# Opening of a hybrid layer: clears in 32-bit words, the recurrence's rates placed earlier, two gelus placed ahead of a pair's exponentials

**Profiler page.** How to read it: one execution, slowest core, us unless ns; L and a number is a source line. 1 busy time by engine, 2 the same in 40 slices (tenths; PEclk the granted TensorE clock), 3 DMA queues, 4 the chain that set the end, 5 groups by cost and what they waited for, 6 DMA issues and landing times.

```text
span 1142.4 us, 18752 instructions; the slowest of 8 cores (1135.7 to 1142.4 us)
## 1 busy us (share of the span) xinstructions
PE 998.1 (87%) x6016; PEld 485.7 (43%) x6016; DVE 657.3 (58%) x988; ACT 526.1 (46%) x755; POOL 149.8 (13%) x278
## 2 busy tenths in 40 slices
PE   1717749998987988999999999999999999999995
PEld 1314224463442444446444444446434444554442
DVE  6588774633778446665587456745684463422136
ACT  3446544245545645226766453246665342321124
POOL 7110222120110121011000210000000110100011
PEclk9856859999999999999999999999999999999998
DMA  9997699999996553977895747936444549454431
GB/s 199 192 185 149 92 133 233 220 206 221 200 174 158 178 184 87 282 223 160 220 235 148 243 139 195 294 98 217 147 120 121 180 160 296 148 184 148 130 102 74
DMA packets 75839, 202.07 MB, mean 177 GB/s; under 512 B 24416, under 2 KB 26592, under 8 KB 75744
## 3 DMA queue, kind: packets, MB, share of 16 engines
q1 hardware_dynamic: 63216, 159.21, 43.6%
q0 software_dynamic: 11952, 40.80, 24.4%
q10 hardware_dynamic: 576, 0.85, 0.4%
HBM read 203.62 MB, written 43.78 MB: 217 GB/s over the span
## 4 chain that ended last, share of the span: by engine, by line
PE 64%; DVE 11%; issue 11%; ACT 10%; DMA 2%; POOL 1%; DVEq 0%; ACTq 0%; SPq 0%; POOLq 0%
PE ps L854 34%; PE ps L1036 6%; PE ps L1046 6%; PE ps L1074 4%; PE ps L1009 4%; PE ps L1021 3%; DVE lcx L1440 3%; PE ps L861 2%; ACT L1088 2%; DMA x_res<-x 2%; PE ps L1058 1%; ACT hm L1088 1%; ACT hm L1178 1%; DVE hid L1576 1%; ACT L1173 1%
## 5 line engine op out<-in xcount | busy, mean ns | idle before, releaser
L854 PE MATMUL ps<-h,slot 128*128 128x512 bf16 x1216 | 273.8, 383 | 0.2
L854 PE MATMUL ps<-hm,slot 128*128 128x512 bf16 x896 | 221.5, 398 | 7.6 <-ACT hm L1088 3.9
L854 PEld LDWEIGHTS ps<-h,slot 128*128 128x128 bf16 x1216 | 119.0, 99 | 145.6 <-issue 8.1
L1576 DVE TENSOR_TENSOR hid<-ftmp,ps 128x512 bf16<-128x512 f32 x88 | 59.4, 684 | 153.1 <-ACT ftmp L1088 90.1
L854 PEld LDWEIGHTS ps<-hm,slot 128*128 128x128 bf16 x896 | 90.0, 102 | 122.4 <-issue 28.3
L1088 ACT ACTIVATE hid<-ps,hcol 128x512 f32<-128x512 f32 x58 | 39.6, 686 | 116.7 <-PE ps L854 116.6
L1036 PE MATMUL ps<-slot,hid 128*128 128x512 bf16 x384 | 87.2, 383 | 3.9 <-DVE hid L1576 2.2
L1088 ACT ACTIVATE ftmp<-ps 128x512 f32<-128x512 f32 x88 | 51.4, 596 | 66.0 <-PE ps L854 53.4
L1440 DVE SCALAR_TENSOR_TENSOR lcx<-a2r,colp_sb,lcx 128x512 f32<-128x512 bf16 (+1 forms) x96 | 72.1, 751 | 10.7 <-DVE lcx L1437 0.5
L753 POOL DMA_DIRECT2D slot<-wall x64 | 35.9, 564 | 284.1 <-PE ps L854 211.1
L1046 PE MATMUL ps<-slot,hid 128*128 128x512 bf16 x320 | 72.0, 379 | 0.0
(11 more groups left out here) (205 smaller groups left out, 1386.4 us busy)
## 6 DMA issues: line engine op xcount, KB each, us to landing
slot<-w_bf SPq DMA_DIRECT2D x185, 512.0 KB, 5.2
slot<-wall POOLq DMA_DIRECT2D x63, 512.0 KB, 14.4
w_bf<-slot SPq DMA_DIRECT2D x52, 512.0 KB, 10.5
x_res<-x SPq DMA_DIRECT2D x16, 512.0 KB, 11.5
out<-x_res SPq DMA_DIRECT2D x15, 512.0 KB, 10.0
w_bf<-wall POOLq DMA_DIRECT2D x11, 512.0 KB, 20.9
stmp<-x SPq DMA_DIRECT2D x10, 512.0 KB, 5.8
gB<-gains SPq DMA_DIRECT2D x8, 512.0 KB, 11.9
```

What stands on the lines that cost most here:

```text
L854: mm = e.matmul(bank, lhsT=w[:, c0 + k * step:c0 + k * step + 128], rhs=rhs(k), start=(k == 0), stop=(k == kt - 1))
L1576: e.tensor_tensor(out=blk(hid, i), in0=F(i % 2), in1=bank_of(("fu", b, i)), op=ALU.mult).then_inc(drained_by(("fu", b, i)), 1)
```

**Old kernel.**

| what | value |
|---|---|
| median of three runs | 1142.43 us |
| profiled execution's own time | 1143.97 us |
| its span, slowest core (0) | 1142.4 us |
| spans of the eight cores | 1135.7 to 1142.4 us |
| TensorE busy | 998.1 us, 87% |
| VectorE, ScalarE, GpSimd busy | 58%, 46%, 13% |
| TensorE busy, 60 to 90 us and 210 to 240 us | 5.71 of 30 us, 28.37 of 30 us |
| GpSimd's clear of E (7680 bf16 a partition), CB, state, sel | 6.53, 0.97, 1.89, 0.55 us, 3.33 to 13.0 us |
| DMA engines' busy share in the 40 slices of the span | 9997699999996553977895747936444549454431 |

**Reference program.**

```python
h = rms_norm(x, g_mix)                        # x: 2048 tokens x 1024 per core
z = h @ w_in + b_in                           # u_a 512, u_b 1024, gate_a 1024, gate_b 1024
# S5 branch: tables from lam, dt; a diagonal complex scan; then
y_a = gelu(y); y_a = y_a * sigmoid(y_a @ w_glu + b_glu)
# RG-LRU branch
xc  = causal_conv(u_b)
r, ig = sigmoid(xc @ w_r + b_r), sigmoid(xc @ w_i + b_i)
log_a = -8 * r * softplus(-lru_lambda)        # softplus(..): the "rates"
a = exp(log_a); bx = sqrt(1 - exp(2 * log_a)) * ig * xc
h_t = a_t * h_(t-1) + bx_t
x = x + (sigmoid(gate_a) * (y_a @ w_a_out) + sigmoid(gate_b) * (y_b @ w_b_out)) @ w_o
# then the SwiGLU FFN, the gated per-layer embedding and a last norm
```

**Change tried.** GpSimd's four clears write float32 words over the same bytes, so half as many elements each. The step `lam` goes from behind `ut` to just behind `xq 3`, ahead of `xs 2`. The steps `sya` and `syb` of the first half go ahead of `lg 3` and `lq 3`. The counts on the setup's semaphores follow the new order; the `AHEAD` edit picks the same entries as before.

```diff
-                    ... ("xq", 3), ("xs", 2), ("xt", 2), ...
+                    ... ("xq", 3), ("lam", 0), ("xs", 2), ("xt", 2), ...
-                    ... ("ub", 3), ("ut", 0), ("ut", 1), ("lam", 0),
+                    ... ("ub", 3), ("ut", 0), ("ut", 1),
-                    ... ("ri", 7), ("lg", 3), ("lq", 3), ("sya", 0), ("sya", 1), ("syb", 0), ("syb", 1), ("zt", 0), ...
+                    ... ("ri", 7), ("sya", 0), ("sya", 1), ("syb", 0), ("syb", 1), ("lg", 3), ("lq", 3), ("zt", 0), ...
...
-                    e.memset(E, 0.0).then_inc(set_p, 1)
-                    e.memset(CB, 0.0).then_inc(set_p, 1)
-                    e.memset(s_bf[:], 0.0).then_inc(set_p, 1)
-                    e.memset(sel, 0.0).then_inc(set_p, 1)
+                    e.memset(hid_f[:, 0:3840], 0.0).then_inc(set_p, 1)
+                    e.memset(hid_f[:, 4352:4864], 0.0).then_inc(set_p, 1)
+                    e.memset(s_bf[:].bitcast(F32), 0.0).then_inc(set_p, 1)
+                    e.memset(sel.bitcast(F32), 0.0).then_inc(set_p, 1)
...
                     e.activation(out=dcol[:, 16:24], in_=colp[:, C_LAM:C_LAM + 8], func=AF.Exp, scale=-1.0).then_inc(set_a, 1)
-                    e.wait_ge(set_a, 8)
+                    e.wait_ge(set_a, 2)
                     e.activation(out=dcol[:, 24:32], in_=dcol[:, 16:24], func=AF.Ln, bias=one_col, scale=1.0).then_inc(set_a, 1)
...
                 elif kind == "lam":
-                    e.wait_ge(set_a, 9)
+                    e.wait_ge(set_a, 3)
                     ts_(dcol[:, 0:8], dcol[:, 24:32], -4.0)
                     ts_(dcol[:, 8:16], dcol[:, 24:32], -8.0)
```

More of the change, by code:

```diff
@@ L50, in add @@
         out.append((kind, b, i, j))
-    for kind, i in (("init", 0), ("k1", 0), ("xq", 0), ("xq", 1), ("xs", 0), ("xq", 2), ("xt", 0), ("xs", 1), ("k2", 0), ("xt", 1), ("xq", 3), ("xs", 2), ("xt", 2), ("xs", 3), ("k2", 1), ("xt", 3),
[1 row of a table removed]
+    for kind, i in (("init", 0), ("k1", 0), ("xq", 0), ("xq", 1), ("xs", 0), ("xq", 2), ("xt", 0), ("xs", 1), ("k2", 0), ("xt", 1), ("xq", 3), ("lam", 0), ("xs", 2), ("xt", 2), ("xs", 3), ("k2", 1), ("xt", 3),
[1 row of a table added]
                     ("lt", 0), ("lt", 1), ("lg", 0), ("lq", 0), ("k4", 0), ("k5", 0), ("sxm", 0), ("le", 0), ("lc", 2), ("lc", 3), ("ri", 2), ("ri", 3), ("ub", 4), ("ub", 5), ("lg", 1), ("lq", 1), ("k5", 1), ("sxa", 0),
@@ L542, in build_nc @@
         ang, scr = s5_in[:].bitcast(F32)[:, 0:16 * NTAB], h2_f[:, 0:16 * NTAB]
-        SET_V = {"init": 11, "logm": 12, "theta": 17, "theta8": 22, "ang": 24, "angle": 28, "mag": 30, "cos": 33, "pow": 36, "cprime": 59, "lam": 61, "E": 69, "half": 75, "out": 81}
+        SET_V = {"init": 11, "logm": 12, "theta": 17, "theta8": 22, "ang": 24, "lam": 26, "angle": 30, "mag": 32, "cos": 35, "pow": 38, "cprime": 61, "E": 69, "half": 75, "out": 81}
         SET_P = {"E": 1, "CB": 2, "state": 3, "sel": 6}
@@ L783, in pool @@
                 elif b == 0 and (kind in ("ri", "k6") or kind == "sym" and i == 0):
-                    entry = AHEAD[i if kind == "ri" else 8 + i if kind == "k6" else 10]
-                    e.dma_start(out=wb_d[entry][:, 0:SLOT], in_=wall_d[entry]).then_inc(dahead, 16)
+                    for entry in AHEAD[i if kind == "ri" else 8 + i if kind == "k6" else 10:][:1]:
+                        e.dma_start(out=wb_d[entry][:, 0:SLOT], in_=wall_d[entry]).then_inc(dahead, 16)
                 elif kind == "glm" and b == 1 and i == 0:
@@ L1111, in act @@
                     e.activation(out=scr, in_=ang, func=AF.Sin, scale=0.5).then_inc(set_a, 1)
-                    e.wait_ge(set_a, 6)
+                    e.wait_ge(set_a, 8)
                     e.activation(out=scr, in_=scr, func=AF.Square, scale=SQRT2).then_inc(set_a, 1)
@@ L1340, in dve @@
                 elif kind == "k3":
-                    e.wait_ge(set_a, 7)
+                    e.wait_ge(set_a, 9)
                     ts_(v3(cosT[:]), scr3[:, :, 16:80], -1.0, 1.0, ALU.mult, ALU.add)
```

**After the run.** The edit saved 0.8% of the run time.

The kernel after took 1133.93 us against 1142.79 us for the kernel before, a ratio of 0.992 with a 95% interval of 0.9903 to 0.9937: 8.9 us less. Run again later on two chips it took 1133.83 and 1133.06 us, ratios of 0.9922 (0.9909 to 0.9936) and 0.9919 (0.9906 to 0.9932). The profiled execution took 1133.74 us on its own; its span is 1131.3 us on its slowest core, now core 1, and 1128.0 us on the shortest.

The account below looks back on a forecast made before the run. TensorE was taken to bound the kernel at the end, idling on setup in the first 180 us; 1.0 - 7.9 - 3 gave about -10 us, less 1.5 us given back: 1134 us predicted, range 1129 to 1140.

Parts of the forecast that it names:

- The clears are off the path, worth nothing.: Opening: the chain of waits runs through the third x tile's transfer, landing after the clears end; they were given nothing.
- The third norm starts near 25.0 and the fourth near 26.3, a loss of 1.0 us.: VectorE's opening: the rates, now ahead of the third norm, wait for ScalarE; the fourth norm starts near 26.3 instead of 25.25.
- The tables come 6.8 us earlier, because VectorE no longer idles 7.46 us.: VectorE's setup: without idling before the rates, the tables TensorE waits for come 7.9 - 1.0, about 6.8 us earlier.
- The first turning comes 6.6 us earlier.: First half's gelus: exponentials and roots now follow them, so the first turning matmuls come about 6.6 us earlier.
- The tables change two or three times more.: ScalarE's function tables, with the gelus moved: they change more often, two or three loads of 1.28 us.
- The second turning keeps only about 3 us, since the displaced roots hold the later pair's recurrence.: Second turning: the later pair's recurrence waits about 4 us for the displaced roots, so only about 3 us is kept.
- Sum -10 us at 180 us.: End of the opening: 1.0 lost at the norms, 7.9 gained at the rates, 3 at the gelus; about -10 us.
- Weight transfers give back 1.5 us.: After the opening: DMA engines over 90% busy until about 370 us, slack of unknown size; 1.5 us given back.

**Why the prediction was right, and where it was wrong.**

The main cause of the 8.9 us is VectorE's in-order wait for the rates, which held back the tables that TensorE waits for. With the rates alone moved, the kernel took 1134.92 us against 1142.41, 7.5 us less; with only ScalarE's exponential and logarithm moved and VectorE's products left in place, 1135.07 us against 1142.61, again 7.5 us less. The gelus add 1.9 us on top (1133.06 against 1134.92 on one chip) and give 2.7 us alone; the clears give nothing.

- **The clears are off the path, worth nothing.** Right: alone they measured 1142.43 us against 1142.49. They end 4.7 us earlier (8.29 against 13.00 us), but the third tile's squares wait for a transfer that lands later than either.
- **The third norm starts near 25.0 and the fourth near 26.3, a loss of 1.0 us.** About right: in the median the third moved by 2.5 us, the fourth and the first `ub` matmul by 0.6 us, or by 1.4 us against two other profiles with the rates in their old place. The path ran through the fourth norm, so most of the third's delay was slack. It hardly reached the tables: with only ScalarE's half moved, and no such delay, they came 0.1 to 0.3 us earlier than with the rates moved whole.
- **The tables come 6.8 us earlier, because VectorE no longer idles 7.46 us.** Right within the scatter: 6.8 us in the median from the profile before, 5.4 us from those two others (the predicted 7.9 less 1.0 is 6.9). TensorE's wait for the tables fell from 20.2 us, on every core, to 12.8 to 13.8 us.
- **The first turning comes 6.6 us earlier.** It came 7.9 us earlier on top of what the rates had gained. The 6.6 us left the gelu's own table load of 1.28 us in front of it, and that load was not needed.
- **The tables change two or three times more.** Wrong: once more. ScalarE's instructions, table loads among them, went from 755 to 756.
- **The second turning keeps only about 3 us, since the displaced roots hold the later pair's recurrence.** This is the step that failed, in size and in reason. It kept 1.0 us beyond what the rates gave (the shift went from 7.7 us at the first S5 output matmul to 8.7 us). The recurrence's scan ended at 158.7 us and its result lay ready for 4 us; what held the second turning was the clearing of the first turning's banks behind the roots, 6.41 us of TensorE's time, and behind TensorE a weight issue that GpSimd takes in order. With the turning also put ahead of the roots, that wait was gone and the second turning came 2.1 us earlier. Only there did GpSimd wait for the recurrence, 5.54 us: the predicted reason was the next hold, and not the one that bound.
- **Sum -10 us at 180 us.** In size it held: -8.8 us at the first matmul of the GLU (the sigmoid gate on the S5 output) and -10.3 us at the output projection; -7.6 and -8.9 us when the profile of the kernel with only the clears changed stands for the kernel before. Most of the missing 2 us of the gelus came back from a term I had not written down, TensorE's clock. The GLU's first sixteen matmuls, on the slowest core before and after:

```profile
181.78 5.38 PE L854 MATMUL ps<-w,slot 128*128 128x512 bf16 x16 [0.98 <-ACT w L1088]
187.00 3.62 PE L854 MATMUL ps<-hm,slot 128*128 128x512 bf16 x16
```

```profile
170.07 3.84 PE L854 MATMUL ps<-w,slot 128*128 128x512 bf16 x16 [0.98 <-ACT w L1088]
173.75 3.62 PE L854 MATMUL ps<-hm,slot 128*128 128x512 bf16 x16
```

The same sixteen took 5.38 us before and 3.84 us after, 1.5 us less; over the eight cores 5.33 to 5.50 us before and 3.84 us on each after. It is the gelus' place that gives this: with the gelus alone moved they took 3.84 us on every core, with the rates alone moved 5.3 to 5.5 us on every core at full clock. (In two later profiles of the kernel after, three of sixteen cores took 5.30 us.) The granted clock of these stretches (182 to 187 us before, 170 to 175 us after) tells where the time went: 0.66 against 1.00, so that before part of the stretch ran at 1.2 GHz and after all of it at 2.4 GHz:

```profile
182.00:187.00 5.00, 5.00 (x17) 1.83 (x16) 1.98 (x2) 2.06 (x3) 0.00 (x0) 0.66 0.99 247
```

```profile
170.00:175.00 5.00, 4.86 (x22) 2.04 (x23) 3.01 (x3) 2.75 (x4) 0.47 (x1) 1.00 1.04 167
```

Why the clock fell there before is not shown. TensorE's wait of 10.0 us had ended 15.6 us earlier, and from 173 to 182 us the clock was back at 1.00; the two waits just ahead of the GLU (1.84 and 0.98 us before, 1.83 and 0.98 us after) are the same in both kernels. After, TensorE waits 2.07 and 6.41 us with the turning between them, and the clock is 1.00 from 162 us on. With the turning put ahead of the roots as well, the wait of 8.21 us moved close to the GLU: its matmuls ran at a granted clock of 0.56, the 2.1 us that the second turning had gained were lost, and the kernel took 1134.84 us at best against a median of 1133.93. In "TensorE: Matmul & The Clock Gate", section "What's actually happening", the Trainium skill says that the array's clock is halved by default and that activity lifts this. The kernel after agrees: its granted clock was 0.50 while TensorE waited (149.6 to 156.0 us), 0.63 in the next 6 us of matmuls and 1.00 from 162 us.

- **Weight transfers give back 1.5 us.** Hardly anything was given back. No wait of TensorE is put down to a transfer in either profile, and the shift of the profile falls only from 10.3 to 10.05 us between the output projection and the end. The busy share that this step leaned on was misread, too: the DMA engines are at nine tenths or more until about 343 us, not 370, and at seven and six tenths from 86 to 143 us.

The times show about 1 us less than the 10.05 us of the profiles. The late opening of the profiled execution before accounts for that: against the profile of the clears alone the shift at the last use of line 1074 is 8.65 us. The parts alone (7.5, 2.7 and 0 us) add up to 10.2 us where the whole gives 8.8 to 9.4. The gelus do not lose this on the way to the output projection, where, core by core, they gain 2.4 us alone and 2.5 us with the rates, counted from the first S5 output matmul; what takes the rest is open.

That 1134 us came out so close to 1133.93 is therefore partly luck: about 2 us too much for the second turning stood against 1.5 us of clock that was not counted and 1.5 us of give-back that hardly came.

One thing stays open: on one chip the rates alone took 1148.9 us, with pairs of neighbouring cores held at a granted clock of 0.81 until about 280 us, and five of eleven runs of the kernel after with the turning moved ahead of the roots showed the same (1145.93 to 1150.22 us). On that chip the kernel before, the gelus alone and the clears alone never showed it. On two other chips it came neither with the rates alone (one chip), nor with only ScalarE's half of them moved (the other), nor with the kernel after (both). It was seen only where that chip and an early opening came together; why, and whether the kernel after would suffer there, is not shown.

**What to carry to other kernels.**

A tiny setup step can stand at the head of an in-order queue and hold back 15 us of work behind it that has nothing to do with it: look for idle time ended by a tiny instruction, and start that one's producer earlier. Here ScalarE's exponential and logarithm alone, moved forward, gave 7.5 us. When a function of ScalarE is moved ahead of others, follow the evictions (the copies that clear TensorE's banks) that still stand behind them: here TensorE had its input early and then waited 6.41 us for banks. Before pricing an earlier arrival, look at the clock that TensorE has when it arrives, and when a change's parts are timed alone, compare core by core and on more than one chip.

**What the hardware showed that I had not expected.**

VectorE stood still for the whole run of GpSimd's clears, not for one of them. Its product of 96 columns, from the two profiles (before, after):

```profile
3.33 6.53 POOL L767 MEMSET hid<- 128x7680 bf16 x1
...
5.42 7.65 DVE L1279 TENSOR_SCALAR hcol<-colp_sb 128x96 f32<-128x96 f32 x1 [2.96 <-DMA colp_sb<-colp]
```

```profile
3.33 3.32 POOL L767 MEMSET hid<- 128x3840 f32 x1
...
5.51 2.85 DVE L1279 TENSOR_SCALAR hcol<-colp_sb 128x96 f32<-128x96 f32 x1 [3.05 <-DMA colp_sb<-colp]
```

It ended at 13.07 and at 8.36 us, each time within 0.1 us of the last of the four clears (13.00 and 8.29). So it did on every core of all ten profiles but one, whenever it had started; on that core, in a later profile of the kernel after, it started behind the last clear and took 0.21 us. The clear itself took half the time for half the elements. The Trainium skill, "SBUF — State Buffer", section "Who interferes with whom", says that GpSimd and some forms of VectorE's instructions lock one another out of a port pair for an instruction's length. If it is that lock, it outlasted three changes of instruction here; that it is the lock is not shown.

TensorE's clock of 0.81 came to two neighbouring cores of a die while the two others of it kept 1.00 (with the rates alone moved, cores 2 and 0, 200 to 280 us), and it ended at about 281 us while the matmuls went on (0.81 from 270 to 281 us, 1.00 from 282 to 289 us on core 2). The Trainium skill, "TensorE: Matmul & The Clock Gate", section "Seeing it yourself", tells of a current limit of 13/16 (0.8125) that takes a whole die once three of its cores run dense matmuls. The level agrees; the reach does not: here it was pairs of cores, on one chip of those used, while in each of the eight profiles without such a pair all eight cores had 1.00 from 200 to 265 us, amid dense matmuls.
